# Decoder layer on eight cores: three sets of TensorE transposes replaced by transposing DMAs

## What was changed

The TensorE transposes of the three kinds are gone, and so are their PSUM banks and the copies out of PSUM. SyncE issues a transposing DMA from SBUF to SBUF in their place: one of 128x2048 bf16 for each of 8 tiles of rows ahead (`xn1` to `hs1`), one of 128x2048 for each of 8 tiles per half of the second norm (`xn2` into `mrg`), and one of 128x512 for each head and 512 positions (`ons` into `oT`), 32 per half. Scale and shift are then applied in place in SBUF by ScalarE (columns 0 to 7) and VectorE (columns 8 to 15). For tiles 0 to 3 of the second norm this in-place work stands after tiles 5 and 6 of the out stage on both engines, where it stood after tiles 4 and 5. The SyncE queue takes the new DMAs between its other issues, each behind a wait for its rows.

```diff
-                if n in (5, 6):
-                    turn_rows(blk, 0, n - 5)
                 part(3, n)
...
                 if f == 0:
-                    e.wait_ge(*act_x.at("turn2", blk, t, 6))
-                    e.wait_ge(*dve_x.at("turn2", blk, t, 7))
+                    e.wait_ge(*act_x.at("shifted", blk, t, 1))
+                    e.wait_ge(*dve_x.at("shifted", blk, t, 1))
...
                         if o == 0 and which == "b":
-                            e.wait_ge(*dve_t.at("turn", blk, 15, t))
+                            e.wait_ge(*turned[t].at(blk, 15))
...
+        def shifted_ahead(i):
+            e.wait_ge(*h1_turned[i % 2].at(i))
             for kc in range(8):
+                col = hs1[i % 2][:, kc, :]
+                ins = e.activation(out=col, in_=col, func=AF.Identity, scale=gscale(0, kc), bias=gshift(0, kc))
+            ins.then_inc(*act_x.inc("shifted", "ahead", i))
...
                 root("x1_root", n, stat[:, 96 + n:97 + n])
-                if n in (4, 5):
-                    turn_rows(blk, 0, n - 4)
+                if n in (5, 6):
+                    shifted(blk, 0, n - 5)
+
+        def shifted(blk, q, part):
             if q == 0 and part == 0:
                 e.wait_ge(*dve_c.at("prm", 1))
+            if part == 0:
+                for n in range(4 * q, 4 * q + 4):
+                    e.wait_ge(*x2_turned[n].at(blk))
+            for kc in range(4 * part, 4 * part + 4):
+                col = mrg[:, kc, q * 512:(q + 1) * 512]
+                ins = e.activation(out=col, in_=col, func=AF.Identity, scale=gscale(1, kc), bias=gshift(1, kc))
+            ins.then_inc(*act_x.inc("shifted", blk, q, part))
...
-                    e.wait_ge(*act_x.at("turn", "ahead", j))
-                    e.wait_ge(*dve_x.at("turn", "ahead", j))
+                    e.wait_ge(*dve_x.at("scaled", "ahead", j))
+                    if j >= 2:
+                        e.wait_ge(*h1_out[j % 2].at(j - 2))
+                    e.dma_start_transpose(out=hs1[j % 2], in_=xn1[j % 2].rearrange("p (k q) -> p k q", k=KC)).then_inc(*h1_turned[j % 2].inc(j))
+                    e.wait_ge(*act_x.at("shifted", "ahead", j))
+                    e.wait_ge(*dve_x.at("shifted", "ahead", j))
                     e.dma_start(out=h1_d[j].rearrange("p (k q) -> p k q", k=KC), in_=hs1[j % 2]).then_inc(*h1_out[j % 2].inc(j))
...
+            def turn_head(h, t):
+                e.wait_ge(*dve_t.at("rows", blk, h, t, 1))
+                e.dma_start_transpose(out=oT[:, h, t * 512:(t + 1) * 512].rearrange("p (s q) -> p s q", s=4), in_=ons[t]).then_inc(
+                    *turned[t].inc(blk, h))
...
+            def turn_rows(n):
+                e.wait_ge(*dve_x.at("scaled", "second", blk, n))
+                e.dma_start_transpose(out=mrg[:, :, n * 128:(n + 1) * 128], in_=xn2[n].rearrange("p (k q) -> p k q", k=KC)).then_inc(
+                    *x2_turned[n].inc(blk))
...
             for n in range(NTT):
                 e.wait_ge(*dve_w.at("x1", blk, n))
                 e.dma_start(out=out_d[blk * NT + n * 128:blk * NT + n * 128 + 128, :], in_=xr[n % 4]).then_inc(*x1_out[n % 4].inc(blk, n))
+                if n >= 1:
+                    turn_rows(n - 1)
                 if 1 <= n <= 4:
-                    e.wait_ge(*dve_x.at("scaled", "second", blk, n - 1))
                     e.wait_ge(*x1_out[(n - 1) % 4].at(blk, n - 1))
                     load_x(("out", blk, n + 3), n + 3, blk * NT + n * 128 + 384, xr)
+            turn_rows(NTT - 1)
```

More of the change, by code:

```diff
@@ L89, in inputs @@
             yield "values", h, kt
-    behind, turns, hold, k = deque(), deque(), 0, 0
+    behind, hold, k = deque(), 0, 0
     yield from inputs(0)
@@ L111, in attention_steps @@
                             if s[2] == s[3] - 1:
-                                turns.append([6, s[0], s[1]])
                                 hold = 2
[L114 to L117, removed]
                 done += 1
@@ L122, in attention_steps @@
     while behind:
[L123 to L128, removed]
+        yield ("attend", *behind.popleft())
 GROUP0 = {"a": 64, "b": 128, "up": 192, "attention": 400}
@@ L304, in program @@
     xf_in = [dsig("x_first_loaded%d" % b) for b in range(7)]
+    h1_turned = [dsig("h1_turned%d" % b) for b in range(2)]
     h1_out, h1_in, gg2_in = ([dsig("%s%d" % (n, b)) for b in range(2)] for n in ("h1_stored", "h1_loaded", "gate2_loaded"))
     x1_out = [dsig("x1_stored%d" % b) for b in range(4)]
+    x2_turned = [dsig("x2_turned%d" % n) for n in range(NTT)]
     x1_in, out_st = ([dsig("%s%d" % (n, b)) for b in range(3)] for n in ("x1_loaded", "out_stored"))
@@ L309, in program @@
     w_in = [dsig("weights%d_loaded" % i) for i in range(3)]
+    turned = [dsig("head_turned%d" % t) for t in range(2)]
     keys_out, values_out, keys_in, values_in = (
@@ L429, in total @@
                 bank.free = dve_g.at("total", j)
[L431 to L441, removed]
         def first_v():
@@ L568, in branch @@
                             total(GROUP0[which] + 4 * o + 2 * t)
-                        if blk == 0 and which == "a" and oc == 1 and t == 1:
-                            turn_ahead(j)
                         gate, prod = ring.take(), ring.take()
@@ L736, in attention @@
                         banks[1].free = dve_t.at("rows", blk, h, t, 1)
[L737 to L744, removed]
             ring.over(4, 4)
@@ L794, in up_stage @@
                         gate_row(1)
-                if i in (2, 3):
-                    turn_rows(blk, 1, i - 2)
                 if f == 0:
-                    e.wait_ge(*act_x.at("turn2", blk, t, 6))
-                    e.wait_ge(*dve_x.at("turn2", blk, t, 7))
+                    e.wait_ge(*act_x.at("shifted", blk, t, 1))
+                    e.wait_ge(*dve_x.at("shifted", blk, t, 1))
                 for gv in range(2):
@@ L869, in rows_ahead @@
             if i >= 2:
-                e.wait_ge(*group.at("turn", "ahead", i - 2, 1))
+                e.wait_ge(*h1_turned[b].at(i - 2))
             else:
@@ L876, in rows_ahead @@
                          bias=epsc[:, 0:1]).then_inc(*act_x.inc("root", "ahead", i))
[L878 to L882, removed]
+        def shifted_ahead(i):
+            e.wait_ge(*h1_turned[i % 2].at(i))
             for kc in range(8):
-                ins = e.activation(out=hs1[i % 2][:, kc, :], in_=pv[:, kc * 128:(kc + 1) * 128], func=AF.Identity, scale=gscale(0, kc),
-                                   bias=gshift(0, kc))
-            ins.then_inc(*act_x.inc("turn", "ahead", i))
+                col = hs1[i % 2][:, kc, :]
+                ins = e.activation(out=col, in_=col, func=AF.Identity, scale=gscale(0, kc), bias=gshift(0, kc))
+            ins.then_inc(*act_x.inc("shifted", "ahead", i))
         e.wait_ge(*cols_in.at())
@@ L974, in branch @@
                     if blk == 0 and which == "a" and o % 2 == 1 and t == 1:
-                        turn_ahead(o // 2)
+                        shifted_ahead(o // 2)
                     if o >= 1:
@@ L979, in branch @@
                         e.wait_ge(*act_m.at("square", blk, 3, NTT - 1))
+                    else:
+                        e.wait_ge(*turned[t].at(blk, 15))
                     e.wait_ge(*group.at(which, blk, o, t, "g"))
@@ L1056, in out_stage @@
                 root("x1_root", n, stat[:, 96 + n:97 + n])
-                if n in (4, 5):
-                    turn_rows(blk, 0, n - 4)
-        def turn_rows(blk, q, part):
+                if n in (5, 6):
+                    shifted(blk, 0, n - 5)
+        def shifted(blk, q, part):
             if q == 0 and part == 0:
                 e.wait_ge(*dve_c.at("prm", 1))
[L1063 to L1069, removed]
+            if part == 0:
[5 more added lines that the diff above has]
+            ins.then_inc(*act_x.inc("shifted", blk, q, part))
         def up_stage(blk):
@@ L1075, in up_stage @@
                 if i in (2, 3):
-                    turn_rows(blk, 1, i - 2)
+                    shifted(blk, 1, i - 2)
                 if i == 0:
@@ L1185, in scaled_ahead, with shifted_ahead @@
             e.tensor_scalar(out=xn1[b], in0=xs[b], scalar1=rs, scalar2=None, op0=ALU.mult).then_inc(*dve_x.inc("scaled", "ahead", i))
[L1187 to L1196, removed]
+        def shifted_ahead(i):
+            e.wait_ge(*h1_turned[i % 2].at(i))
+            for kc in range(8, 16):
+                col = hs1[i % 2][:, kc, :]
+                ins = e.tensor_scalar(out=col, in0=col, scalar1=gscale(0, kc), scalar2=gshift(0, kc), op0=ALU.mult, op1=ALU.add)
+            ins.then_inc(*dve_x.inc("shifted", "ahead", i))
         e.wait_ge(*cols_in.at())
@@ L1339, in branch @@
                         if blk == 0 and which == "a" and oc == 1 and t == 1:
-                            turn_ahead(j)
+                            shifted_ahead(j)
                         tf, py, mo = tmpf[t], psum[which, blk, o, t, "y"], mrg[:, o, t * 512:(t + 1) * 512]
@@ L1435, in attention @@
```

(37 more changed lines are left out.)

## The program it belongs to

```python
h = rmsnorm(x, pre_norm1_g) * (1.0 + scale1) + shift1
z = h @ w_in
u, v, q_lat, kv_lat, k_pe, g_a, g_b = jnp.split(z, IN_SPLITS, axis=-1)
y_a = gmlp_spatial_gating(gelu(u), gelu(v), ...) @ w_branch_a
y_b = mla_attention(q_lat, kv_lat, k_pe, positions, ...) @ w_branch_b   # causal, 16 heads
merged = sigmoid(g_a) * y_a + sigmoid(g_b) * y_b
x = x + gate1 * rmsnorm(merged @ w_out, post_norm1_g)

h = rmsnorm(x, pre_norm2_g) * (1.0 + scale2) + shift2
up = causal_dwconv(h @ w_up, conv_w, conv_b)
gate_h, val_h = jnp.split(up, 2, axis=-1)
x = x + gate2 * rmsnorm((silu(gate_h) * val_h) @ w_down, post_norm2_g)
```

## Where the time went without the edit

| | |
|---|---|
| time, median of 3 runs | 4325.8 us (4320.92 to 4652.25) |
| the profiled execution | 4323.86 us, span 4322.3 us on its slowest core |
| spans of the 8 cores | 4299.5 to 4322.3 us |
| granted TensorE clock of the cores | 0.983 to 0.99 |
| TensorE matmul busy | 4164.7 us (96%) |
| VectorE busy | 1791.6 us (41%) |
| ScalarE busy | 1440.6 us (33%) |
| DMA moved | 438.49 MB, mean 101 GB/s |

### Its profile

One profiled execution on the slowest core, in us unless ns is written; L12 is line 12 of the kernel. 1 busy time (PEld: TensorE's weight loads), 2 busy tenths in 40 slices (PEclk: granted clock), 3 DMA queues, 4 the chain that ended last, 5 costly groups with the idle time before them and its releaser, 6 DMA issues.

```text
span 4322.3 us, 62280 instructions; the slowest of 8 cores (4299.5 to 4322.3 us)
## 1 busy us (share of the span) xinstructions
PE 4164.7 (96%) x22586; PEld 2024.6 (47%) x22586; DVE 1791.6 (41%) x3469; ACT 1440.6 (33%) x2594; POOL 127.2 (3%) x210
## 2 busy tenths in 40 slices
PE   3999998899999999999999999999999999999999
PEld 2444445554444444444444444666444444444444
DVE  1644447743266765520014104343122655555103
ACT  4233334420154444410043102766201544444101
POOL 0000000000000000000020000000000000000000
PEclk9889998999999999999999999999999999999999
DMA  9937843577566563334594332112334633333356
GB/s 208 161 69 137 171 85 84 98 156 117 105 159 105 103 115 74 73 72 86 119 159 80 76 78 53 39 39 75 88 78 95 168 80 78 78 78 66 75 104 175
DMA packets 56808, 438.49 MB, mean 101 GB/s; under 512 B 5792, under 2 KB 5824, under 8 KB 30016
## 3 DMA queue, kind: packets, MB, share of 16 engines
q0 software_dynamic: 31248, 334.51, 42.8%
q1 hardware_dynamic: 25264, 100.00, 7.0%
HBM read 714.40 MB, written 46.19 MB: 176 GB/s over the span
## 4 chain that ended last, share of the span: by engine, by line
PE 88%; DMA 6%; DVE 4%; issue 1%; ACT 1%; DVEq 0%; POOL 0%; SPq 0%; ACTq 0%; POOLq 0%
PE ps L805 24%; PE ps L824 14%; PE ps L575 10%; PE ps L586 10%; PE ps L553 5%; PE ps L755 4%; PE ps L729 3%; DMA sb_wslot<-w_up 3%; PE ps L712 3%; PE ps L713 3%; PE ps L514 3%; PE ps L478 2%; DMA sb_wslot<-w_uv 2%; PE ps L608 2%; PE ps L663 1%
## 5 line engine op out<-in xcount | busy, mean ns | idle before, releaser
L805 PE MATMUL ps<-sb_mrg,sb_wslot 128*128 128x512 bf16 x5632 | 1222.7, 380 | 5.4 <-DMA sb_wslot<-w_up 5.4
L805 PEld LDWEIGHTS ps<-sb_mrg,sb_wslot 128*128 128x128 bf16 x5632 | 552.0, 98 | 672.2 <-issue 13.1
L586 PE MATMUL ps<-sb_big,sb_wslot 128*128 128x512 bf16 x2048 | 462.9, 379 | 0.0
L575 PE MATMUL ps<-sb_big,sb_wslot 128*128 128x512 bf16 x2048 | 462.9, 379 | 0.0
L824 PE MATMUL ps<-sb_wslot,sb_big 128*128 128x512 bf16 x2048 | 460.8, 379 | 0.0
L586 PEld LDWEIGHTS ps<-sb_big,sb_wslot 128*128 128x128 bf16 x2048 | 200.4, 98 | 241.6
L824 PEld LDWEIGHTS ps<-sb_wslot,sb_big 128*128 128x128 bf16 x2048 | 200.4, 98 | 241.6
L575 PEld LDWEIGHTS ps<-sb_big,sb_wslot 128*128 128x128 bf16 x2048 | 200.0, 98 | 237.4
L981 ACT ACTIVATE sb_scr<-ps 128x512 f32<-128x512 f32 x128 | 76.4, 597 | 686.8 <-PE ps L575 686.6
L1522 DVE SCALAR_TENSOR_TENSOR sb_xtr<-sb_xtr,sb_cols 128x512 f32<-128x512 f32 x240 | 180.4, 752 | 267.3 <-ACT sb_xtr L1088 259.7
L1087 ACT ACTIVATE sb_xtr<-ps 128x512 f32<-128x512 f32 x240 | 143.4, 598 | 427.3 <-PE ps L805 423.4
(11 more groups left out here) (270 smaller groups left out, 4586.1 us busy)
## 6 DMA issues: line engine op xcount, KB each, us to landing
sb_wslot<-w_up POOLq DMA_DIRECT2D x44, 2048.0 KB, 13.2
sb_wslot<-w_ada POOLq DMA_DIRECT2D x24, 2048.0 KB, 23.5
sb_wslot<-w_down POOLq DMA_DIRECT2D x28, 1408.0 KB, 9.5
sb_wslot<-w_uv POOLq DMA_DIRECT2D x16, 2048.0 KB, 17.8
sb_wslot<-w_ag POOLq DMA_DIRECT2D x16, 2048.0 KB, 13.4
sb_wslot<-w_bg POOLq DMA_DIRECT2D x16, 2048.0 KB, 14.7
sb_scr<-x SPq DMA_DIRECT2D x23, 1024.0 KB, 11.6
sb_wslot<-w_out POOLq DMA_DIRECT2D x8, 2048.0 KB, 15.9
```

Of the source, the lines that this page charges most:

```text
L575: ins = e.matmul(pg, lhsT=wv[:, kc, 256 + oc * 128:256 + (oc + 1) * 128], rhs=h[:, :, kc, :], start=(kc == 0), stop=(kc == KC - 1))
L586: ins = e.matmul(py, lhsT=wv[:, g, oc * 128:(oc + 1) * 128], rhs=src, start=(g == 0), stop=(g == 15))
L805: ins = e.matmul(out, lhsT=wv[:, kc, c0:c0 + 128], rhs=mrg[:, kc, t * 512:(t + 1) * 512], start=(kc == 0), stop=(kc == KC - 1))
```

## Measured

Change in run time: +4.2%.

The change made the kernel slower: 4506.37 us median of 4 runs (4496.87 to 5121.11) beside 4399.19 us for the kernel before in 4 runs. In some executions of every kernel here the cores of one or both dies ran at a lower clock; the medians above hold such executions, all ratios and single times leave them out, and where a profile is of such an execution (that of the kernel with small packets in branch a) it is read on cores 0 to 3, whose clock was not lowered. The ratio is 1.0416, 95% interval 1.0363 to 1.0469, which is some 180 us. The profiled execution took 4496.87 us with a span of 4495.3 us, beside 4323.86 and 4322.3 us before. The forecast was 4300 us.

The account below looks back on a forecast made before the run. The prediction took TensorE to bound the kernel: 4326 us, less 30 for heads and rows ahead, less 3 for the second norm, plus 5 for late weights, about 4298 us. It predicted 4300 us, range 4270 to 4365 us.

Parts of the forecast that it names:

- TensorE bounds the kernel, and what is taken off it counts in full: TensorE's matmuls are busy for 96% of the span, so time taken off TensorE counts in full unless a wait replaces it.
- the heads and the rows ahead: Transposes removed from TensorE in these two parts, with the small wait, save about 30 us in all.
- Late weights in branch a, 5 us: Branch a already has a DMA share of 0.71, so 5 us of late weights are allowed.
- The second norm nets 0 to 5 us: Before the up stage: about 4 us lost per half, against about 5 us gained from transposes of tiles 4 to 7.
- The strongest way to the other side: Transposing DMAs delay branch a's weights 10 us for each of 8 tiles, pre-up tiles 20 us per half; near 4420 us.

## Afterwards

### Why the prediction was wrong

The main cause, outright: the transposing DMAs met weight loads and landed late, in branch a 52 to 93 us after their issue at the longest, and TensorE stood behind them. On the slowest core it waited 100.1 us for the sigmoid of branch a, 78.3 us for the scaled columns before the up stage and 55.5 us in attention. With nearly all weights of branch a left unloaded the same DMAs landed within 17 us on every core, the wait for the sigmoid was gone, and the kernel took 4453 to 4458 us in place of 4497 to 4514. With the same weights sent in packets of 1024 B in place of 16384 B they landed within 29 us and that wait was 6.5 us at most. With nearly all weights of the kernel in such packets no landing took over 36 us, but the kernel still took 4427 to 4445 us, 2.6% more than before: shorter waits before the up stage remained, and the small packets had a price of their own.

- **TensorE bounds the kernel, and what is taken off it counts in full.** Right in direction; the amount was not measured by itself. On the slowest core the span grew by 183.9 us and TensorE's waits by 212.1 us, so 28 us came back. The forecast credited 30 us to the heads and the rows ahead alone; the transposes of all three sets had been busy for 52.9 us. TensorE's mean granted clock fell from 0.988 to 0.965 on this core, near 0.5 in the holes; what that took back of the saving was not separated.
- **Late weights in branch a, 5 us.** The contention was foreseen with the wrong victim. TensorE waited for no weights of branch a on any core; it waited for the transposing DMA, though the weights slowed too (36 GB/s in all during the longest hole).
- **In-order queues.** The sum had no term for what stands behind a late landing. ScalarE's wait for the DMA stood ahead of the sigmoids, VectorE's ahead of the head's normalisation, and SyncE itself was held for up to 64 us on this core while it issued one such DMA, with the next store and tiles behind it.
- **The second norm nets 0 to 5 us.** The missed term is again the landing. The forecast let the out matmuls end 5 us sooner and the up stage start some 4 us later, a wait of about 9 us. (Its own rows add up to some 2 us later, not 4.) Measured in the first half: 17.9 us of idle, of which up to 7.0 us came from ScalarE's wait for tile 3's DMA, which landed 14 us after its issue; the other 11 us are near what the later place of the scaling was to cost. In the second half that DMA took 54.9 us and the wait was 60.4 us. With this part alone in the kernel, four of the cores waited 31 to 42 us in two halves, the other four 74 to 132 us.
- **The strongest way to the other side** had late weights in branch a and late tiles before the up stage, with an end at 4420 us. The tiles were late as it said; in branch a it again named the weights. Slower by over 2% was given a chance of 0.13, and the loss of some 180 us was about twice the 94 us that this way came to. Each set of transposing DMAs cost time by itself: the rows ahead alone made the kernel 2.6% slower, the heads alone 0.8%, the second norm alone took 4435.95 us, and in the mean over the cores the three add up to 141 us of the 145 us that the whole change cost. The slowest core of the whole change lost 39 us more than the mean, since the delays fall differently on each core.

What stays open is the second stage of the delay, which makes the longest landings: 63 of the 93 us in the longest of branch a. After 26 us of taking turns with large packets and 4 us in which 796 small ones went, both kinds crawled: weight packets of up to 26 us, a quarter of the small ones of 1.2 to 2.5 us, 36 GB/s in all. In the whole change every landing of over 41 us met a weight packet of over 10 us. In the kernel before no weight packet took over 10 us; with small packets for nearly all weights none did either. So in these runs it came only with transposing DMAs and large weight packets together, but why the engines stall so is not shown.

### What to carry to other kernels

A DMA made of many small packets must be judged by the packets of what runs beside it, not by its bytes or its time alone: it got one packet in for each large one, so here it landed about when the bulk loads beside it had ended. Its slack must cover those loads (25 to 31 us for two of 2 MB), and here even that did not hold, as some landings took three times as long for a reason that stayed open. Before work is moved from a saturated engine to DMA, look at which in-order queue will wait for the landing and what stands behind that wait; a median of 2.8 us to landing did not save the heads, since on the slowest core the waits for five of 64 cost more than all their transposes on TensorE. Where such a DMA must stay, keep it clear of bulk loads or send those in smaller packets, and check what the small packets cost the loads.

### What the runs showed of the hardware that was not expected

- A 128x2048 bf16 transposing DMA is 2048 packets of 256 B, which landed in 4.2 to 4.9 us at the fastest; 128x512 landed in 2.4 us at the fastest.
- Issuing one held SyncE's queue for 1.2 us (128x512) and 1.8 us (128x2048) at the least, and for up to 64.1 us on the slowest core and 75.3 us on another.
- With the weights of branch a in packets of 1024 B all queues moved 171 GB/s in a stretch of it, beside 173 before with packets of 16384 B, but with nearly all loads in small packets the software queue's share of the DMA engines rose from 41.7% to 54.5% for the same 334.5 MB.
- Only transposing DMAs beside large weight packets brought weight packets of over 10 us: 9 to 44 on each core of the whole change, none in the kernel before, none with nearly all weights in packets of 1024 B.
